# A hybrid decoder layer: first weight slabs and first row tile of the output projection loaded in the block before

### What is the reference?

```python
h = rms_norm(x, norm_mix); proj = h @ w_in                      # (t, D_IN)
o_gdn = gdn_branch(...)                                         # gated delta rule, 4 heads of 128
o_dsa = dsa_attend(...)                                         # sparse attention, 4 heads of 128
mixed = jnp.concatenate([o_gdn, o_dsa], axis=-1)                # (t, 1024)
x = x + jnp.einsum('bte,ed->btd', mixed, w_out)                 # w_out: 1024 x 1024
h = rms_norm(x, norm_ffn)
x = x + w_down(silu(gate) * up),  [gate, up] = conv3(h @ w_up) + b
```

### Which lines change?

Three slabs of `w_out` and the first tile of `d_mix` get tiles of their own at the high end of SBUF, opened before the merged block and closed after the projection. SyncE issues their two loads (1.5 MB and 0.5 MB) in the merged block after the stores of the seventh of the eight pairs, once the first stores of tile 0 have landed. Two semaphores that belong to no block tell that they are there. In the projection ScalarE issues five weight loads, not eight, and SyncE only loads the residual rows for tile 0; the first splits read the new tiles.

```diff
+        slab = lambda k: K.w_first[:, k, :] if k < AHEAD else w[:, k, :]
...
-            def load(j, b, n=P):
+            def load(j, b, n=P, rows_only=False):
                 rows = ds(j * 256 + b * P, P) if n == P else slice(SEQ, TOK)
-                sp.wait_ge(s_mm[b], 4 + j)
-                sp.dma_start(m[b][:, :, 0:n], K.d_mix[:, :, rows].rearrange("k p n -> p k n")).then_inc(s_m[b], 16)
+                if not rows_only:
+                    sp.wait_ge(s_mm[b], 4 + j)
+                    sp.dma_start(m[b][:, :, 0:n], K.d_mix[:, :, rows].rearrange("k p n -> p k n")).then_inc(s_m[b], 16)
...
-            load(0, 0)
+            load(0, 0, rows_only=True)
...
-            for k in range(KD):
+            for k in range(AHEAD, KD):
                 act.dma_start(w[:, k, :], w_out[k * P:(k + 1) * P, :]).then_inc(s_w[k], 16)
...
-                act.wait_ge(s_m[b], 4 + j * 16 + 16)
+                act.wait_ge(s_m[b], 4 + j * 16 + b * 16)
...
-            split(0, 0)
+            act.wait_ge(K.s_first_m, 16)
+            act.activation(mh[0][:, :, :], K.m_first[:, :, :], ACT.Copy).then_inc(s_mh[0], 1)
+            act.wait_ge(K.s_first_w, 16)
             for k in range(KD):
-                act.wait_ge(s_w[k], 4 + 16)
-                act.activation(wh[:, k, :], w[:, k, :], ACT.Copy).then_inc(s_wh, 1)
+                if k >= AHEAD:
+                    act.wait_ge(s_w[k], 4 + 16)
+                act.activation(wh[:, k, :], slab(k), ACT.Copy).then_inc(s_wh, 1)
...
-            lower(0, 0)
+            dve.wait_ge(s_mh[0], 4 + 1)
+            dve.tensor_tensor(ml[0][:, :, :], K.m_first[:, :, :], mh[0][:, :, :].bitcast(F32), ALU.subtract).then_inc(s_ml[0], 1)
             for k in range(KD):
                 dve.wait_ge(s_wh, 4 + k + 1)
-                dve.tensor_tensor(wl[:, k, :], w[:, k, :], wh[:, k, :].bitcast(F32), ALU.subtract).then_inc(s_wl, 1)
+                dve.tensor_tensor(wl[:, k, :], slab(k), wh[:, k, :].bitcast(F32), ALU.subtract).then_inc(s_wl, 1)
...
+            if j == N // 2 - 2:
+                sp.wait_ge(self.s_st[0], 16)
+                ahead()
...
+AHEAD = 3
...
+        K.w_first, K.m_first = K.on_right("w_first", [P, AHEAD, D]), K.on_right("m_first", [P, KD, P])
...
-                rule.sync(sp, beside2(att2.sync(sp, {})), pairs)
+                def ahead():
+                    sp.wait_ge(att2.s_st[LATE.index(0) % 2], 16)
+                    sp.dma_start(K.m_first[:, :, :], K.d_mix[:, :, 0:P].rearrange("k p n -> p k n")).then_inc(K.s_first_m, 16)
+                    sp.dma_start(K.w_first[:, :, :], K.w_mix.rearrange("(k p) n -> p k n", p=P)[:, 0:AHEAD, :]).then_inc(K.s_first_w, 16)
+                rule.sync(sp, beside2(att2.sync(sp, {})), pairs, ahead)
```

More of the change, by code:

```diff
@@ L21 @@
 from contextlib import ExitStack, contextmanager
+import itertools
 import math
@@ L1831, in load_z, with sync @@
         sp.dma_start(self.z[n % 2][:, :, :], self.K.d_z[:, :, n * P:(n + 1) * P].rearrange("m p n -> p m n")).then_inc(self.s_z[n % 2], 16)
-    def sync(self, sp, side, pairs):
+    def sync(self, sp, side, pairs, ahead):
         S, N = self.S, self.N
@@ L3172, in build @@
         K.s_k, K.s_v = (held.enter_context(nc.semaphore(n)) for n in ("gathered_k", "gathered_v"))
+        K.s_first_m, K.s_first_w = (held.enter_context(nc.semaphore(n)) for n in ("first_m", "first_w"))
+        right = held.enter_context(ExitStack())
+        K.on_right = lambda name, shape: right.enter_context(nc.sbuf_tensor(name, shape, F32, side="right"))
+        K.w_mix = ins["w_out"].rearrange("l k n -> (l k) n")
         with ExitStack() as mixer:
@@ L3211, in build @@
             mix(nc, K, ins["x_prompt"].rearrange("b t d -> (b t) d"), ins["x_sample"].rearrange("b t d -> (b t) d"),
-                ins["w_out"].rearrange("l k n -> (l k) n"), ins["norm_ffn"].rearrange("l d -> (l d)"))
+                K.w_mix, ins["norm_ffn"].rearrange("l d -> (l d)"))
+            right.close()
             K.ht = keep("ht_high", [P, KD, TOK], F32R, hidden)
```

### What does the profiler show before the change?

How to read it: one execution, slowest core, us unless ns; L and a number is a source line. 1 busy time by engine, 2 the same in 40 slices (tenths; PEclk the granted TensorE clock), 3 DMA queues, 4 the chain that set the end, 5 groups by cost and what they waited for, 6 DMA issues and landing times. The chain is left out here.

```text
span 4478.2 us, 52241 instructions
## 1 busy us (share of the span) xinstructions
PE 3913.8 (87%) x19882; PEld 3191.5 (71%) x19882; DVE 2178.8 (49%) x4270; ACT 1549.6 (35%) x2446; POOL 653.2 (15%) x530
## 2 busy tenths in 40 slices
PE   7778887898859877888888887989999999979999
PEld 4445454455448556787777776889999999958787
DVE  5528988988953485333433333344444444420200
ACT  2115555665735323333333332132222222221211
POOL 0000000000000003222222220011111111124443
PEclk9889998999969678798998888999999999989999
DMA  2242221121142201110111004312121111154433
GB/s 93 73 113 69 56 60 49 53 64 34 47 143 84 63 9 46 42 35 27 44 36 30 22 9 158 114 40 57 38 57 38 51 43 46 39 179 150 127 119 108
DMA packets 286955, 298.53 MB, mean 67 GB/s; under 512 B 33711, under 2 KB 231215, under 8 KB 281738
## 3 DMA queue, kind: packets, MB, share of 16 engines
q1 hardware_dynamic: 271278, 256.80, 19.9%
q0 software_dynamic: 2112, 20.97, 1.2%
q10 hardware_dynamic: 13376, 18.25, 1.2%
HBM read 202.15 MB, written 94.10 MB: 66 GB/s over the span
## 5 line engine op out<-in xcount | busy, mean ns | idle before, releaser
L530 PE MATMUL chan_p_g<-ht,chan_w 128*128 128x412 f32 (+1 forms) x1760 | 676.5, 528 | 63.2 <-ACT chan_flat L578 34.1
L935 PE MATMUL up_p_g<-ht_high,up_wh 128*128 128x412 f32 (+1 forms) x1760 | 617.4, 351 | 0.1
L935 PE MATMUL up_p_g<-ht_low,up_wh 128*128 128x412 f32 (+1 forms) x1760 | 615.3, 350 | 0.0
L935 PE MATMUL up_p_g<-ht_high,up_wl 128*128 128x412 f32 (+1 forms) x1760 | 615.1, 350 | 0.0
L530 PEld LDWEIGHTS chan_p_g<-ht,chan_w 128*128 128x128 f32 x1760 | 341.9, 197 | 309.3 <-issue 229.2
L956 ACT ACTIVATE up_pre<-up_p_g 128x412 f32<-128x412 f32 (+1 forms) x220 | 113.2, 515 | 738.0 <-PE up_p_g L935 738.0
L1334 ACT ACTIVATE chan_signed<-chan_sc,chan_trial 128x512 bf16<-128x512 f32 (+6 forms) x224 | 304.9, 1361 | 148.5 <-DVE chan_trial L1389 127.8
L935 PEld LDWEIGHTS up_p_g<-ht_high,up_wh 128*128 128x128 f32 x1760 | 331.5, 188 | 1.7 <-POOL up_wl L992 0.5
L935 PEld LDWEIGHTS up_p_g<-ht_low,up_wh 128*128 128x128 f32 x1760 | 331.4, 188 | 1.2
L935 PEld LDWEIGHTS up_p_g<-ht_high,up_wl 128*128 128x128 f32 x1760 | 331.1, 188 | 0.5
L1024 DVE TENSOR_SCALAR up_acc<-up_pre,up_taps 128x2048 f32<-128x2048 f32 x44 | 59.3, 1347 | 557.4 <-ACT up_pre L956 557.4
(11 more groups left out here) (557 smaller groups left out, 7127.5 us busy)
## 6 DMA issues: line engine op xcount, KB each, us to landing
down_a<-scratch_act SPq DMA_DIRECT2D x88, 512.0 KB, 3.7
scratch_act<-up_acc SPq DMA_DIRECT2D x22, 1028.0 KB, 5.2
up_w<-in_w_up SPq DMA_DIRECT2D x44, 512.0 KB, 6.4
chan_iq<-scratch_iq SPq DMA_DIRECT2D x28, 512.0 KB, 7.2
scratch_qkv<-chan_acc SPq DMA_DIRECT2D x12, 1028.0 KB, 4.6
mid_raw<-scratch_qkv SPq DMA_DIRECT2D x16, 768.0 KB, 5.4
chan_w<-in_w_in SPq DMA_DIRECT2D x22, 512.0 KB, 4.5
proj_x<-in_x_prompt SPq DMA_DIRECT2D x16, 512.0 KB, 3.6
```

The lines of the kernel that those rows point to most:

```text
L530: last = pe.matmul(p_g[u % BANKS][:, 0:cols.stop - cols.start], weights[:, k, :], K.ht[:, k, cols], start=(k == 0), stop=(k == KD - 1))
L935: last = pe.matmul(p_g[u][:, 0:cols.stop - cols.start], wp[s][:, k, :], hp[:, k, cols], start=(k == 0 and m == 0), stop=(k == KD - 1 and m ...
```

### How fast was the old version?

| | us |
|---|---|
| median of 3 runs | 4493.49 (4490.5 to 4498.58) |
| the profiled execution's own time | 4479.46 |
| its span | 4478.2 |
| TensorE matmul busy | 3913.8 (87%) |
| VectorE busy | 2178.8 (49%) |
| ScalarE busy | 1549.6 (35%) |
| mean granted TensorE clock | 0.914 |

### What was predicted before the run?

Matmuls idle 24.43 us at the border behind the row tile's load; starting at 2697.4 to 2700.6 instead of 2711.07 saves 10.5 to 13.7 us, likeliest some 11.5, giving 4482 us, 8 times in 10 between 4477 and 4488.

### Did it help?

Run time stayed within half a per cent, down by 0.37%.

The changed kernel took 4477.16 us (median of 6 runs, 4471.13 to 4480.84); the kernel before 4493.81 us (6 runs, 4485.91 to 4498.58). The ratio is 0.9963 with a 95% interval from 0.9951 to 0.9975, which is 16.6 us less (11.2 to 22.0).

What follows compares the result with a forecast made beforehand.

Steps and rivals of the forecast that it cites:

- the first row tile's load: At the border to the output projection: ScalarE's rounding waited 23.61 us for it, within 24.43 us of idle matmuls.
- The credits: VectorE's two operations at the projection's start still need SyncE's credits: at best matmuls from about 2697.4, at worst 2700.6.
- The slabs: Three slabs on chip at the projection's start: ScalarE issues five loads in place of eight, 2.7 us in place of 4.27.
- The sum: Projection's start with tile and three slabs on chip: 2695.0 + 1.23 + 9.17/8 gives matmuls from about 2697.4.
- The five slabs still loaded in the projection, and the second row tile, in time: In the projection: slabs 3 to 7, issued by 2694, needed from about 2703, arrive in time; second row tile doesn't hold.
- The early 2 MB: Two early loads go out in the merged block's last pair, with nothing seen waiting on them.
- The feared stall of SyncE's queue: Merged block's last pair: early loads block the queue, about 16 us against 12 gained, giving 4497 us; slower had chance 0.03.
- what the start gains should stay gained: After the projection's start: TensorE is busy without a gap, 60.00 of 60.00 us, so the 10.5 to 13.7 us should last.

### Why was the prediction nearly right?

The forecast was some 11.5 us less, 4482 us, between 4477 and 4488; 4477.16 lies just inside its lower edge. The main cause is the one it named: the first row tile's load stood at the head of the chain to the first matmul. SyncE issued it only 10.7 us after the last store of the block before. Some 3.4 us of that passed before ScalarE's first issue in the projection as well; the rest is SyncE's own clears and credits of semaphores and the load of the gain. The load then took 8.9 us until ScalarE could start. With it gone TensorE's idle time at the border fell from 24.43 to 12.46 us. With the tile loaded early alone, and all eight slabs loaded as before, idle fell to 13.06 us and the kernel took 12.1 us less (6.7 to 17.5).

- **The credits.** The forecast had VectorE's first operations still under SyncE's credits, with matmuls 10.5 to 13.7 us sooner. They came 12.0 sooner, counted from the last store of the block before. In the trace VectorE starts 1.4 us after the rounding of the tile has ended, released by SyncE's credit. With handshakes between the engines that need no credit, TensorE's idle time fell by another 1.55 us, to 10.91, in a single run.
- **The slabs.** The sum took tile and slabs as one. Apart they are unequal: the three slabs loaded early alone cut idle by 4.0 us, to 20.46, by leaving fewer transfers in flight beside the tile, which then took 5.0 us and not 8.9. On top of an early tile they add 0.6 us. They take three issues from ScalarE (2.89 against 4.84 us in all), but from there on the credits hold VectorE, so most of those 2 us is not gained; with the credits out of the way too, idle was 2.15 us shorter than with the tile early alone (13.06 to 10.91). The Trainium skill, "DMA: Bandwidth & Descriptors", section "Queues, rings and completion order", says that a DMA engine takes turns, packet by packet, among the queues that have work for it. The traces agree as far as they go: the tile on SyncE's queue took 8.9 us with eight slabs on ScalarE's queue and 5.0 with five. The turns themselves are in no trace.
- **The five slabs still loaded in the projection, and the second row tile, in time.** This held: TensorE was busy without a gap from the first matmul at 2706.35 to 2740.
- **The early 2 MB.** Forecast to cost nothing in the merged block. With both loaded early and neither used the time stayed (ratio 0.9998, 0.9989 to 1.0007), and the merged block took 859.6 us, where the unchanged kernel took 866.7 and 859.9. The feared stall of SyncE's queue, 4497 us, did not come: the two issues took 0.51 and 0.61 us.
- **What missed: "what the start gains should stay gained".** Of 12.0 us some 1.6 went again, so that the stretch from the last store of the merged block to the end is 10.4 us shorter (1790.3 to 1779.9). In a second pair of traces 1.2 of 11.5 went, which leaves 10.3. The first tile's multiplication loses 0.9 us, 13.55 in place of 12.68 at a granted clock of 0.83 in place of 0.88, with no wait in it. But this comes back at the end of the projection: at the next block's first up-projection matmul the changed kernel is 11.9 us ahead again. The loss that stays is mostly in that up-projection, which took 998.4 us in both traces of the changed kernel and 997.0 to 997.7 in the six others, with TensorE full in it. No run tells where that comes from.
- **The size.** The first medians gave 16.6 us, more than the border holds. Measured again the two kernels lay 10.3 us apart (ratio 0.9979, 0.9968 to 0.999). The difference is most likely scatter ahead of the border: in two traces of the unchanged kernel the two blocks there took 1444.4 and 1454.6 us, while the part behind took 1790.3 and 1790.4. By the traces the forecast's 11.5 us was about 1 us too much, and the first measurement lay high, which put 4477.16 at the edge of the range. The 10.4 us of the traces lie just under the first interval (11.2 to 22.0) and inside the second (4.5 to 14.4).

### What carries over to other kernels?

At a border between blocks, look for the load that the first operation needs and ask when its issuer gets to it. Here the path was held by an issuer busy with semaphores and by other transfers in flight, and loading 0.5 MB early brought 11.4 of 12.0 us, while 1.5 MB more brought 0.6, since by then the credits held the path. After such a load is gone, read the releaser in the new trace: here it was the credits, worth another 1.55 us. Where the blocks ahead scatter by 10 us, measure a change of this size from the last event ahead of it to the end of the span.

### What did the runs show of the hardware?

The first matmuls after the idle time ran at the lower of TensorE's two levels (1.2 of 2.4 GHz): pairs of them started 0.85 us apart, and later 0.45. In both traces of the changed kernel the lower level lasted through five pairs and part of a sixth, in both of the kernel before through three and part of a fourth, although the idle time was half as long:

```profile
2709.05 1.05 PE L747 MATMUL mix_p_y<-mix_wh,mix_mh 128*128 128x512 f32 x2
2709.90 1.05 PE L747 MATMUL mix_p_y<-mix_wl,mix_mh 128*128 128x512 f32 x2
2710.76 0.78 PE L747 MATMUL mix_p_y<-mix_wh,mix_ml 128*128 128x512 f32 x2
2711.38 0.63 PE L747 MATMUL mix_p_y<-mix_wh,mix_mh 128*128 128x512 f32 x2
```

```profile
2713.77 0.76 PE L744 MATMUL mix_p_y<-mix_wh,mix_mh 128*128 128x512 f32 x2
2714.37 0.62 PE L744 MATMUL mix_p_y<-mix_wl,mix_mh 128*128 128x512 f32 x2
```

The first fence is of the changed kernel, whose projection starts at 2706.35, the second of the kernel before, which starts at 2711.07. The rise came 4.4 to 5.0 us after the start in the one and 2.7 to 3.3 in the other. It doesn't go by the length of the idle time: with the credits avoided and 10.91 us idle the fourth pair already took 0.70 us, like the fourth pair of the kernel before (0.76), which had idled 24.43 us. What sets it is open. Its price in the first tile is some 0.6 us in the second pair of traces (13.51 against 12.91 us) and 0.9 in the first.

The issue of the first residual rows on SyncE's queue took 4.42, 3.99 and 4.26 us in the three traces in which the row tile's load stood directly ahead of it and eight slabs had been issued on ScalarE's queue. With five slabs it took 1.21 us. With no tile load ahead of it, it took 0.54 us even beside eight slabs, in the run with the tile alone loaded early, and 0.51 beside five.
